# Halo tokens' output projection in four column groups of TensorE, with a LayerNorm across the groups

**Profiler page.** One profiled execution on the slowest core, in us unless ns is written; L12 is line 12 of the kernel. 1 busy time (PEld: TensorE's weight loads), 2 busy tenths in 40 slices (PEclk: granted clock), 3 DMA queues, 4 the chain that ended last, 5 costly groups with the idle time before them and its releaser, 6 DMA issues.

```text
span 795.0 us, 16296 instructions; the slowest of 8 cores (792.5 to 795.0 us)
## 1 busy us (share of the span) xinstructions
PE 775.7 (98%) x5243; PEld 408.6 (51%) x5243; DVE 489.6 (62%) x767; ACT 380.9 (48%) x631; POOL 305.5 (38%) x379
## 2 busy tenths in 40 slices
PE   7899999999999999999999999999999999999994
PEld 6556666654444444445555566766444444444441
DVE  1322268985655677556565557985655654887467
ACT  1223367554545585244555478545424447635421
POOL 4121148864101136446211015955500113783293
PEclk9999999999999999999999999999999999999998
DMA  8988879997798794654699797995657787441022
GB/s 122 159 153 149 174 121 159 145 145 157 180 198 175 193 174 61 82 78 79 131 196 191 166 197 138 149 168 80 109 135 185 148 201 172 68 66 29 1 96 116
DMA packets 76355, 108.26 MB, mean 136 GB/s; under 512 B 24272, under 2 KB 45264, under 8 KB 75760
## 3 DMA queue, kind: packets, MB, share of 16 engines
q0 software_dynamic: 28944, 61.22, 47.9%
q1 hardware_dynamic: 47328, 45.99, 23.6%
HBM read 116.45 MB, written 16.78 MB: 168 GB/s over the span
## 4 chain that ended last, share of the span: by engine, by line
PE 89%; DVE 4%; DMA 3%; issue 2%; POOL 1%; ACT 0%; DVEq 0%; ACTq 0%; POOLq 0%
PE ps L552 58%; PE ps L1043 21%; PE ps L705 8%; DMA xT<-xint 3%; DVE mem L587 1%; PE ps L735 1%; PE ps L749 1%; PE ps L944 1%; DVE xT L587 1%; DVE mem L582 1%; DVE mem L924 1%; POOL wrg L493 0%; ACT mem L578 0%; POOL xT L503 0%; DVE stt L1057 0%
## 5 line engine op out<-in xcount | busy, mean ns | idle before, releaser
L552 PE MATMUL ps<-xT,wrg 128*128 128x384 bf16 (+6 forms) x2816 | 519.1, 339 | 1.5 <-DMA xT<-xint 1.5
L552 PEld LDWEIGHTS ps<-xT,wrg 128*128 128x128 bf16 x2816 | 272.1, 98 | 231.0 <-issue 15.3
L578 ACT ACTIVATE mem<-ps 128x512 f32<-128x512 f32 (+12 forms) x284 | 131.5, 485 | 178.1 <-PE ps L552 138.8
L1043 PE MATMUL ps<-wo,yb 128*128 128x512 bf16 (+1 forms) x792 | 184.3, 379 | 0.0
L582 POOL TENSOR_TENSOR yb<-mem 128x512 bf16<-128x512 f32 (+3 forms) x120 | 128.3, 1074 | 133.1 <-ACT mem L578 60.2
L493 POOL DMA_DIRECT2D wrg<-w_in_r x144 | 80.3, 560 | 205.6 <-PE ps L552 133.6
L578 ACT ACT_TABLE_LOAD x72 | 92.4, 1283 | 68.4 <-DVE mv L1081 54.1
L1043 PEld LDWEIGHTS ps<-wo,yb 128*128 128x128 bf16 (+1 forms) x792 | 77.1, 98 | 89.9 <-issue 2.2
L578 ACT ACTIVATE mem<-mem,par 128x384 f32<-128x384 f32 (+3 forms) x80 | 57.4, 727 | 72.9 <-DVE mem L582 62.3
L587 DVE SCALAR_TENSOR_TENSOR Rb<-Rb,ps 128x512 f32<-128x512 f32 (+1 forms) x60 | 41.1, 685 | 72.8 <-PE ps L1043 72.8
L587 DVE SCALAR_TENSOR_TENSOR mem<-mem,par 128x384 f32<-128x384 f32 (+3 forms) x80 | 66.0, 825 | 14.7 <-ACT mem L578 10.5
(11 more groups left out here) (57 smaller groups left out, 379.9 us busy)
## 6 DMA issues: line engine op xcount, KB each, us to landing
wrg<-w_in_r POOLq DMA_DIRECT2D x144, 256.0 KB, 6.1
mem<-mem SPq DMA_DIRECT2D x64, 135.0 KB, 3.6
Rb<-xin SPq DMA_DIRECT2D x16, 512.0 KB, 6.5
x1s<-Rb POOLq DMA_DIRECT2D x16, 512.0 KB, 4.7
Rb<-x1s SPq DMA_DIRECT2D x13, 512.0 KB, 5.2
mem<-mem SPq DMA_DIRECT2D x64, 103.0 KB, 5.1
wo<-w_out_r POOLq DMA_DIRECT2D x24, 256.0 KB, 9.4
out<-Rb POOLq DMA_DIRECT2D x8, 512.0 KB, 4.2
```

The lines of the kernel that those rows point to most:

```text
L552: o = P.add("pe", lambda e, kk=kk: e.matmul(bk.ap[:, 0:N], lhsT=wrg_t[:, s, kk, :], rhs=xT(kk, tok0, N), start=(kk == 0), stop=(kk == 7)), ...
L578: return P.add("act", lambda e: e.activation(out=out, in_=in_, func=func, **kw), reads=reads, writes=writes, cost=cost).fin
L1043: o = P.add("pe", lambda e: e.matmul(Po.ap[0:n, :], lhsT=yb_t[:, ec, off:off + n], rhs=wo_t[:, ec, h * 512:(h + 1) * 512], start=(idx == 0 ...
```

**Timings so far.**

| | before |
|---|---|
| time, median of 3 runs | 795.95 us (795.69 to 894.35) |
| profiled execution | 796.79 us; its slowest core's span 795.0 us |
| PE busy | 775.7 us (98%) |
| DVE, ACT, POOL busy | 62%, 48%, 38% |
| granted clock of TensorE, mean per core | 0.992 to 0.997 |

**Computes.**

```python
def hybrid_layer(x, ...):
    h = jnp.einsum("btd,de->bte", x, w_in)                        # (B, T, 4608)
    ...                                                           # y_a, y_b, y_c: causal mixers, up to 31 tokens back
    y = jnp.concatenate([y_a, y_b, y_c], axis=-1)                 # (B, T, 1536)
    out = jnp.einsum("bte,ed->btd", y, w_out)                     # (B, T, 1024)
    return layer_norm(DEEPNORM_ALPHA * x + out, ln_g, ln_b)       # mean and variance over the 1024

def reference(x, ...):
    for l in range(2):
        x = hybrid_layer(x, ...)
    return x
```

**Change tried.** The 32 halo tokens get a function of their own, `p2_halo`. The 1024 output features are cut into four quarters of 256; quarter q of all 32 tokens lies on partitions 32q to 32q+31, and the four quarters' matmuls (128x32 stationary, 256 columns moving) go to the four column groups of the array by `tile_position`. There are 48 such matmuls in 12 steps instead of 24 of 512 columns in 24 steps. Each partition then has a quarter of a token's features: the LayerNorm takes mean and variance of each quarter, and one float32 matmul with a 128x128 averaging matrix (`avg`, a new input) combines the four. The residual and the LayerNorm's weights are loaded per quarter (nine loads instead of one), and the DMA transpose of 32x1024 becomes four of 32x256. `Clock` checks a woken generator's condition again before it resumes it.

```diff
--- before.py
+++ after.py
@@ -227,12 +227,15 @@
         self.seq = 0
         self.t = 0.0
 
-    def spawn(self, t, gen):
-        heapq_push(self.heap, (t, self.seq, gen))
+    def spawn(self, t, gen, cond=None):
+        heapq_push(self.heap, (t, self.seq, gen, cond))
         self.seq += 1
 
     def step(self):
-        self.t, _, gen = self.heap.pop(0)
+        self.t, _, gen, cond = self.heap.pop(0)
+        if cond is not None and not cond():
+            self.parked.append((cond, gen))
+            return
         while True:
             want = next(gen, None)
             if want is None:
@@ -250,7 +253,7 @@
         keep = []
         for want, gen in self.parked:
             if want():
-                self.spawn(self.t, gen)
+                self.spawn(self.t, gen, want)
             else:
                 keep.append((want, gen))
         self.parked = keep
@@ -306,6 +309,7 @@
     pool_w_d = nc.dram_tensor("pool_w_r", [NL, 128, 512], F32, kind="ExternalInput").ap()
     par_d = nc.dram_tensor("params", [NL, 128, 4 * NPAR], F32, kind="ExternalInput").ap()
     lnbc_d = nc.dram_tensor("lnbc", [NL, 128, 2048], F32, kind="ExternalInput").ap()
+    avg_d = nc.dram_tensor("avg", [128, 128], F32, kind="ExternalInput").ap()
     w4_d = nc.dram_tensor("w4", [NL, 128, 128], F32, kind="ExternalInput").ap()
     dmask_d = nc.dram_tensor("dmask", [128, 32], F32, kind="ExternalInput").ap()
     aux_d = nc.dram_tensor("aux", [128, 17], F32, kind="ExternalInput").ap()
@@ -995,6 +999,7 @@
         wanted = set()
 
         FREE_XT = len(chunks) - 3
+        R_hl = mk("hl", 9)
         R_far = [mk("far%d_" % i, 2) for i in range(3)]
 
         def home(s):
@@ -1012,15 +1017,102 @@
                     for b in blocks(0, HALO + TB):
                         for k in range(8):
                             inherit(r, R_xT[b][k])
-            if li == 0:
+            if xi is None:
+                for q in range(4):
+                    rows = slice(32 * q, 32 * q + 32)
+                    P.add("sp", lambda e, q=q, rows=rows: e.dma_start(out=ap[rows, 0:256], in_=xin[tok:tok + n, 256 * q:256 * q + 256]),
+                          writes=[R_hl[2 * q]], dma=True, cost=0.5, land=0.2)
+                    P.add("sp", lambda e, q=q, rows=rows: e.dma_start(
+                        out=ap[rows, 256:768].rearrange("p (a d) -> p a d", a=2),
+                        in_=lnbc_d[0].rearrange("p (a d) -> p a d", a=2)[rows, :, 256 * q:256 * q + 256]),
+                          writes=[R_hl[2 * q + 1]], dma=True, cost=0.5, land=0.2)
+                P.add("sp", lambda e: e.dma_start(out=ap[:, 768:896], in_=avg_d), writes=[R_hl[8]], dma=True, cost=0.5, land=0.2)
+            elif li == 0:
                 P.add("sp", lambda e: e.dma_start(out=ap[0:n], in_=xin[tok:tok + n, :]), writes=res, dma=True, cost=0.5, land=1.8)
             else:
                 P.add("sp", lambda e: e.dma_start(out=ap, in_=x1_d[xi]), reads=[R_x1[xi]], writes=res, dma=True, cost=0.5, land=1.8)
 
         tr = [0]
 
+        def p2_halo(s):
+            u, tok, n, xi = chunks[s]
+            off = tok
+            St, Rr = home(s)
+            Rr = Rr + R_hl
+            xr, ga, be = St[:, 0:256], St[:, 256:512], St[:, 512:768]
+            avg, st4, c2 = St[:, 768:896], St[:, 896:902], St[:, 902:904]
+            mvq, mq, sdq = St[:, 904:906], St[:, 906:908], St[:, 908:910]
+            R_s, R_q = Res("hs"), Res("hq")
+            bk = {}
+            p2left[u] = p2left.get(u, 0) + 12
+
+            def mm(idx):
+                ec = EC_ORDER[idx]
+                if idx == 0:
+                    ck.until(lambda: loads[0] > s)
+                    bk[0] = main_bank(2)
+                ck.until(lambda: (u, ec, 0) in ydone)
+                p2left[u] -= 1
+                Po = bk[0]
+                for q in range(4):
+                    o = P.add("pe", lambda e, q=q: e.matmul(
+                        Po.ap[32 * q:32 * q + 32, 0:256], lhsT=yb_t[:, ec, off:off + 32], rhs=wo_t[:, ec, 256 * q:256 * q + 256],
+                        start=(idx == 0), stop=(idx == 11), tile_position=(0, 32 * q)),
+                        reads=[R_y[ec][b] for b in blocks(off, n)] + [R_wo[ec]], writes=Po.res if (idx, q) in ((0, 0), (11, 3)) else [],
+                        cost=mmc(256) / 4)
+                if idx == 11:
+                    spawn(o.fin, chain())
+
+            def small(fn, reads, writes):
+                return P.add("dve", fn, reads=reads, writes=writes, cost=0.2).fin
+
+            def chain():
+                Po = bk[0]
+                f = stt(xr, xr, ALPHA, Po.ap[:, 0:256], ALU.mult, ALU.add, Rr + Po.res, [Rr[0]], psum=True)
+                Po.free()
+                yield f
+                f = small(lambda e: e.bn_stats(out=st4, in_=xr), [Rr[0]], [R_s])
+                yield f
+                f = small(lambda e: e.bn_aggr(out=mvq, in_=st4), [R_s], [R_q])
+                yield f
+                small(lambda e: e.tensor_copy(out=c2[:, 0:1], in_=mvq[:, 0:1]), [R_q], [R_s])
+                f = small(lambda e: e.scalar_tensor_tensor(out=c2[:, 1:2], in0=mvq[:, 0:1], scalar=mvq[:, 0:1], in1=mvq[:, 1:2],
+                                                           op0=ALU.mult, op1=ALU.add), [R_q], [R_s])
+                yield f + 0.5
+                Pm = yield from new_bank()
+                o = P.add("pe", lambda e: e.matmul(Pm.ap[:, 0:2], lhsT=avg, rhs=c2, start=True, stop=True), reads=Rr[1:] + [R_s],
+                          writes=Pm.res, cost=0.3)
+                yield o.fin
+                f = small(lambda e: e.tensor_copy(out=mq, in_=Pm.ap[:, 0:2]), Pm.res, [R_q])
+                Pm.free()
+                yield f
+                f = small(lambda e: e.scalar_tensor_tensor(out=mq[:, 1:2], in0=mq[:, 0:1], scalar=mq[:, 0:1], in1=mq[:, 1:2],
+                                                           op0=ALU.mult, op1=ALU.subtract), [R_q], [R_q])
+                yield f
+                f = act(sdq[:, 0:1], mq[:, 1:2], AF.Sqrt, [R_q, R_eps], [R_s], scale=-1.0, bias=eps_t[:, 0:1])
+                f = max(f, stt(xr, xr, mq[:, 0:1], ga, ALU.subtract, ALU.mult, Rr + [R_q], [Rr[0]]))
+                yield f
+                f = small(lambda e: e.reciprocal(out=sdq[:, 1:2], in_=sdq[:, 0:1]), [R_s], [R_s])
+                f = stt(xr, xr, sdq[:, 1:2], be, ALU.mult, ALU.add, Rr + [R_s], [Rr[0]])
+                yield f
+                f = act(p2b_t[:, s % 2, 0:256], xr, AF.Identity, [Rr[0], R_aux], [R_p2b[s % 2]], scale=aux_t[:, 0:1])
+                chunk_done[s] = True
+                spawn(f + 1.0, call(lambda: load_Rb(s + NRB)))
+                yield f + 0.2
+                a, w = XT_TILES[0]
+                dst = xT_t[:, 8 * a:8 * (a + w)].rearrange("p (q j t) -> p q j t", q=4, j=2)[:, :, :, tok - a:tok - a + 32]
+                for q in range(4):
+                    P.add("sp", lambda e, q=q: e.dma_start_transpose(out=dst[:, q], in_=p2b_t[32 * q:32 * q + 32, s % 2, 0:256]),
+                          reads=[R_p2b[s % 2]], writes=[r for b in blocks(tok, n) for r in R_xT[b][2 * q:2 * q + 2]], dma=True,
+                          cost=0.7, land=0.3)
+                tr[0] += 1
+
+            return [lambda idx=idx: mm(idx) for idx in range(12)]
+
         def p2_chunk(s, final):
             u, tok, n, xi = chunks[s]
+            if xi is None:
+                return p2_halo(s)
             li, blk = UNITS[u]
             off = tok - blk * (HALO + TB)
             pp = s % 2
@@ -1125,10 +1217,7 @@
                 if xi is not None:
                     fst = P.add("pool", lambda e: e.dma_start(out=x1_d[xi], in_=Rt), reads=Rr, writes=[R_x1[xi]], dma=True,
                                 cost=0.6, land=1.8).fin
-                if xi is None:
-                    f = act(p2b_t[0:n, pp, :], Rt, AF.Identity, Rr + [R_aux], [R_p2b[pp]], scale=aux_t[0:n, 0:1])
-                else:
-                    f = act(p2b_t[0:n, pp, :], Rt, AF.Copy, Rr, [R_p2b[pp]])
+                f = act(p2b_t[0:n, pp, :], Rt, AF.Copy, Rr, [R_p2b[pp]])
                 chunk_done[s] = True
                 spawn(max(fst, f) + 1.0, call(lambda: load_Rb(s + NRB)))
                 yield f + 0.2
@@ -1306,7 +1395,8 @@
         w4[i] = cbw.reshape(8, 4, 4, 4, 32).transpose(4, 1, 2, 3, 0).reshape(128, 4, 4, 8)
     dmask = np.repeat(np.eye(32, dtype=np.float32), 4, axis=0)
     return dict(w4=w4.reshape(NL, 128, 128), dmask=dmask, w_in_r=w_in_r, w_out_r=w_out_r, pool_w_r=pool_w_r,
-                params=params.reshape(NL, 128, 4 * NPAR), lnbc=lnbc)
+                params=params.reshape(NL, 128, 4 * NPAR), lnbc=lnbc,
+                avg=np.tile(np.eye(32, dtype=np.float32), (4, 4)) / 4)
 
 def _shard_x(x):
     shards = []
```

**Estimate beforehand.** The prediction took TensorE to bound the kernel where the change acts: 5.3 us of halo matmuls less 2.2 us for the new ones less 0.5 us for averaging gives 2.6 us less, forecast 793.2 us, between 791.6 and 796.6 us.

**After the run.** The kernel now needs 0.69% less time.

| | before | after |
|---|---|---|
| time, median | 795.95 us | 790.88 us (790.38 to 790.98, 5 runs) |
| ratio of the times | | 0.9931, 95% interval 0.9916 to 0.9947 |
| profiled execution | 796.79 us | 790.98 us; its slowest core's span 789.4 us |
| PE busy | 775.7 us | 767.9 us (97%) |
| DVE, ACT, POOL busy | 62%, 48%, 38% | 61%, 48%, 39% |

The change made the kernel 5.1 us faster by the medians (4.2 to 6.7 us by the interval of the ratio), twice the 2.6 us forecast.

The account below looks back on a forecast made before the run.

Parts of the forecast that it names:

- That TensorE bounds this stretch and matmul time taken out comes out of the end: First unit's output projection interleaved with the next unit, 178.5 to 278.3 us: TensorE busy in all 99.8 us.
- The halo before: Halo chunk's output projection in the kernel before: 24 matmuls of 512 columns at 0.22 us, about 5.3 us.
- The halo after: The 48 half-width halo matmuls: 1.4 us if they scale, 2.8 us if held at the convolution's pace; taken as 2.2 us.
- The averaging matmul and a wait before it: New float32 averaging matmul in the halo's LayerNorm and a short wait before it: 0.5 us together, an estimate.
- The slower case that the forecast named: Averaging matmul emitted too early, or a later group delayed: TensorE stands still some 5 us, time about 798 us.
- The other parts of the change cost nothing that shows on TensorE: Extra loads and transposes lie in queues on which nothing waits there; VectorE's smaller halo part is off the path.

**Why the prediction had the way right and the size wrong.**

The main cause of the measured gain is that the 32 halo tokens' output projection takes less of TensorE, which is busy without a gap in that stretch: 5.59 us of matmuls before, 1.68 us after and 0.12 us for the new averaging matmul. On most cores the stretch from the first halo matmul to the last projection matmul went from 604.7 us to 600.8 us, 3.9 us of the 5.1 us between the medians (795.95 us to 790.88 us). With a fixed order of the semaphore waits in both kernels it is 3.8 us.

The forecast was 793.2 us, between 791.6 and 796.6 us, from a sum of 5.3 us (the halo's matmuls before) less 2.2 us (after) less 0.5 us (the averaging matmul and its wait). Two steps of it failed: the sum put the new matmuls too dear, and the forecast let everything else of the kernel keep its time, a term put at nothing without a reason. (795.95 less 2.6 is 793.35 us, a little over the 793.2 us that the forecast states.)

- **That TensorE bounds this stretch and matmul time taken out comes out of the end: right.** With the same 48 matmuls one column group after another, and all the rest of the change kept, the halo took 4.19 us and the kernel 793.36 us against 791.08 us with the groups side by side (the waits in the same fixed order in both): 2.5 us of matmuls, 2.5 us of the stretch, 2.3 us of time.
- **The halo before, put at 5.3 us: a little low.** It was 5.59 us. The forecast took ten matmuls at 2.26 us for halo and full chunks alike; that is the halo's figure, and ten of a full chunk took 2.16 us. The ten that are part halo, part full chunk took 2.37 us, more than ten of either kind.
- **The halo after, put at 2.2 us between 1.4 and 2.8: too high.** This is the first step that failed. It was 1.68 us. The forecast allowed for short matmuls being held by weight loads and issue at the convolution's 0.058 us each. They were not: 1.35 us for forty is 0.034 us each, close to the 0.029 us of half a convolution matmul. The Trainium skill, "TensorE: Matmul & The Clock Gate", section "Measured speedup vs the span model", gives a pack of tiles about the duration of one matmul and some 4 ns for each further tile. This trace agrees: in the changed kernel the starts inside a set of four are 0.002 to 0.005 us apart. Most sets follow each other at about 0.11 us, the pace of a single matmul of 256 columns where the groups come one after another (0.109 us).
- **The averaging matmul and a wait before it, put at 0.5 us: too high.** It took 0.12 us and waited for nothing; its input had been ready for 2.3 us. The slower case that the forecast named (TensorE standing still for 5 us there) did not come about.
- **These three terms together** are 0.3 + 0.5 + 0.4 = 1.2 us, which turns the forecast gain of 2.6 us into 3.8 us, what the trace shows (5.59 - 1.68 - 0.12). With them put right the sum gives about 792.1 us, still inside the forecast range; the time left the range by the parts that the sum had no term for.
- **What the sum had no term for, the second step that failed: 0.7 to 0.8 us ahead of the halo.** On all eight cores the stretch from the first convolution to the first halo matmul went from 136.7 or 136.8 us to 136.0 or 136.1 us, though the instruction lists of the four compute engines are the same there. Near 163 us a VectorE and a GpSimd instruction come within 0.1 us of each other; when GpSimd is first, VectorE's takes 1.19 us and not 0.46 us, the VectorE instruction behind it ends later, and TensorE waits 1.2 us for that one's result. Which is first hangs on the order in which each instruction's semaphore waits are issued, and that came from iterating over a set. With that order fixed one way in the kernel before (the wait on the own engine last), nothing else changed, the stretch was 135.8 us and the wait gone; fixed the other way, 136.7 to 136.8 us and the wait there; the times were 795.45 and 796.26 us. So this part is not the change's merit. The Trainium skill, "SBUF — State Buffer", section "Who interferes with whom", says that a VectorE instruction with two SBUF inputs contends with a GpSimd instruction that reads SBUF, and that "Issue order, not op shape, decides who blocks." The trace agrees: 0.46 against 1.19 us on VectorE, 0.90 against 1.15 us on GpSimd, by who starts first.
- **The rest, about 0.4 us** (5.1 - 3.9 - 0.8), is less than the uncertainty of the gain (4.2 to 6.7 us) and is not settled. About 0.3 us of it lies outside the cores' spans: the time is 1.79 to 1.92 us longer than the longest span in 44 runs of the kernel before with any order of waits, and 1.48 to 1.61 us in 18 runs of the changed kernel, for a reason that was not tested. The tail behind the last projection matmul went from between 11.1 and 11.4 us to between 10.8 and 11.0 us, but it is 10.9 to 11.0 us also in the kernel before with the own engine's wait last, so it is no merit of the change. The start, where the first convolution comes at 39.8 to 42.1 us, differs from core to core in both kernels.
- **The other parts of the change cost nothing that shows on TensorE, as the forecast had it.** Four transposes in place of one (5.97 us of the queue's time in place of 1.46 us) and nine loads in place of one go through the SyncE queue, and TensorE waits for none of them in that stretch. The edit of `Clock`, put into the kernel before alone, leaves every engine's instruction list as it was, but for the order of waits, which differs from build to build.

**What to carry to other kernels.**

A matmul that uses only 32 of the array's columns leaves three quarters of it idle; if the output columns can be cut into four, four column groups side by side give almost all of it back (5.59 us to 1.68 us), provided that neighbours in the program lie in different groups (4.19 us where they do not). When a small gain is measured, compare the stretches that the change does not touch as well: here 0.7 to 0.8 us came from semaphore waits whose order changed from one build to the next, and a fixed order of waits makes two kernels comparable.

**What the runs showed of the hardware that was not expected.**

The order in which instructions issue their semaphore waits decided a race for 1.0 to 1.2 us of TensorE's time, in the same way on all eight cores. On the VectorE instruction of the race the order is worth 0.07 us; GpSimd's start moved by 0.05 to 0.13 us between the orders. The runs changed the order in every instruction at once, so how much of the race hangs on the one instruction was not separated.

Column groups overlap even when the program does not alternate them. With all twelve matmuls of one group before those of the next, the starts of the forty halo matmuls in the first visit were this far apart (core 0, us, read from the trace):

```
0.119 0.109 0.109 0.110 0.109 0.109 0.109 0.109 0.006 0.103 0.016 0.094 0.015 0.094 0.016
0.109 0.109 0.109 0.109 0.109 0.006 0.104 0.016 0.093 0.016 0.093 0.017
0.109 0.109 0.109 0.109 0.109 0.006 0.104 0.016 0.093 0.016 0.093 0.017
```

Inside a group they follow at 0.109 us. Around each change of group four pairs start 0.006 to 0.017 us apart, although in a program order of twelve and twelve only one pair of neighbours lies in two groups. It looks as if matmuls of the next group started beside the last four of the old one; the trace does not say which record belongs to which group, so this reading is argued, not shown. That more than three pairs overlapped, the times bear out: 48 x 0.109 is 5.2 us, the three neighbouring pairs at the changes of group could save 0.3 us of it, and 4.19 us were measured, with a stretch 2.5 us longer than with the groups side by side.
